# Prompt attention: a step's scores ahead of its turn on TensorE

## The chip, the cores and the metric

The kernel runs on one core of a Trainium2 chip. The metric is the device time of one execution in microseconds (us); the median of three runs is what counts. One more execution was taken with the hardware profiler, and all rows below are from it.

## The reference

One inference step of a two-layer decoder trunk, for 1024 new prompt tokens and for 8 x 4 sampled tokens. Layer 0 is a Conformer convolution branch, layer 1 differential attention with 16 query heads in 4 groups, each group with one key and value head. The change is in the prompt's part of layer 1, which computes, cut to what matters:

```
def diff_attend(q, k, v, q_pos, k_pos, lam):
    s = jnp.einsum('ntkgch,nskch->nkgcts', q, k, preferred_element_type=jnp.float32) * SCALE
    mask = k_pos[None, :] <= q_pos[:, None]
    s = jnp.where(mask, s, -jnp.inf)
    p = jax.nn.softmax(s, axis=-1)
    a = p[:, :, :, 0] - lam * p[:, :, :, 1]
    return jnp.einsum('nkgts,nskv->ntkgv', a, v.astype(jnp.float32))
```

Each head has two maps (c = 0, 1) with keys of 64 numbers each; their softmaxes are subtracted, and the difference weighs values of 128 numbers. All is float32; a product of two float32 tensors is made of three matmuls on parts (high by high, high by low, low by high).

## The kernel before

The program is a row of stages, each a block in which every engine has its own instruction list, written out by hand in Python; engines wait for each other on semaphores only. Nothing plans or reorders: the order of the calls in the source is the order of an engine's queue. The stage of interest is the prompt attention (lines 1570 to 1955).

Its unit is a score tile: 128 queries by up to 512 keys, for both maps, in two banks of PSUM. A head has 8 query blocks; the first four have one unit each (128, 256, 384 and 512 keys), the last four two units each (512 keys, and the rest of 128 to 512). That makes 12 units, and so 12 steps, a head (`UNITS`), 48 a group of 4 heads (`NU`), 192 in all. Below, step 0 to step 11 count within a head. The last unit of a query block is masked on its diagonal.

Step y does on each engine the newest unit's work and that of units some steps older (`LAG = 6`):

- TensorE (`step`, L1724): `turn` of unit y - 6, `scores` of unit y, then parts of `values` (those of `VALUES`, which fall on steps 1, 2, 3, 6, 7, 8 and 9 of the next head) and `total`, eight matmuls of one column at steps 1 and 7. In the first step of a group (`late`) the scores stand behind the values.
- `scores` (L1664) waits until the exponentials of unit y - 2 are done, since the two sets of two banks take turns, and at a new group also for the new keys' low part (`k_ready`).
- `turn` (L1687) transposes 1 to 4 blocks of 128 x 128 of the finished difference `p` into a bank of PSUM. It waits for GpSimd's sum of the two maps (`comb_done`) and, as two banks take turns, for VectorE's low part of the group two units before (`lo_done`).
- VectorE: `maxes` of unit y (L1855), `coefficients` of the block before (L1859 to L1879), `lo` of unit y - 6 (L1888: the low part of the turned group).
- ScalarE: `hi` of unit y - 6 (L1793: the turned group copied as high part), then `exp` of unit y (L1777, two maps), for wide blocks `weight` (L1782), and at steps 4 and 10 the finished head's output (L1800, L1802). It makes the values' high part at step 10 of a group's first head.
- GpSimd: `join` of a block (L1928 to L1935: both maps scaled and added) and, once a group, the values' low part (L1919).

The steps are written out once ahead of a loop over groups, once in its body, and once behind it (L1738 to L1744).

Of the kernel before, what the change touches and what calls it, by code (L numbers as in the profile page):

```python
# [134 lines left out]
def build(nc, a, o):  # L135

    ctx = ExitStack()
    with ctx:
        def sem(name):

            return ctx.enter_context(nc.semaphore(name))
# [308 lines left out]
        with nc.Block() as block:  # L450
            @block.sync
            def _(sp):
                sp.dma_start(small[:, :], a["c_small"]).then_inc(consts_in, 16)
                for t in range(QT):
                    sp.dma_start(xin[:, t, :], a["x_prompt"][0, t * P:(t + 1) * P, :]).then_inc(x_in[t][0], 16)
                sp.dma_start(xin[0:NS_TOK, QT, :], a["x_sample"].rearrange("b t d -> (b t) d")).then_inc(x_in[QT][0], 16)
                for r, name, n in ((C_NG1, "norm_g", 16), (C_FNG, "final_norm_g", 8), (C_DWB, "conv_dw_b", 16),
                                   (C_LNG, "conv_ln_g", 16), (C_LNB, "conv_ln_b", 16), (C_SUB, "attn_subln_g", 1)):
                    v = a[name] if name == "final_norm_g" else a[name].rearrange("l d -> (l d)")
                    sp.dma_start(vecs[r:r + n, :], v.rearrange("(k p) -> k p", p=P)).then_inc(vec_in, 16)  # L460
                for i, name in enumerate(("attn_lambda_q1", "attn_lambda_k1", "attn_lambda_q2", "attn_lambda_k2")):
                    sp.dma_start(lamv[:, i, :], a[name]).then_inc(lam_in, 16)
                sp.dma_start(dwin[:, :], a["conv_dw_w"][0]).then_inc(dw_in, 16)
                sp.dma_start(ptab[:, :], a["page_table"].rearrange("(o b) p -> o (b p)", o=1)).then_inc(lam_in, 16)
                for s, kind in ((0, 0), (1, 1)):
                    sp.dma_start(raw[s][:, :, :], conv_src(0, kind)).then_inc(raw_in[s], 16)
                sp.wait_ge(xe_act, NXT)
                sp.wait_ge(xe_dve, NXT)
                sp.wait_ge(Norm.std_ready, 1)
                sp.dma_start(stg[:, :, :], st_src).then_inc(st_loaded, 16)  # L470
                sp.dma_start(res_d[0], Y[:, :, :]).then_inc(res_out[0], 16)
# [140 lines left out]
        class OutProj:  # L612
# [3 lines left out]
            y = [sem(f"y_done{s}") for s in range(2)]  # L616
# [975 lines left out]
        def due(y, top, steps):  # L1592

            return [(j, steps[y - UNITS * j]) for j in range(min(y, top - 1) // UNITS + 1) if y - UNITS * j in steps]

        def tile_of(y):

            j, r = divmod(y, UNITS)
            return (QT * j + r, 0) if r < 4 else (QT * j + 4 + (r - 4) // 2, r % 2)
# [5 lines left out]
        def tgroups(x):  # L1605

            j, i = divmod(x, QT)
            first = 12 * j + (i if i < 4 else 4 + 2 * (i - 4))
            return [(first + n, 4 * n, min(4, i + 1 - 4 * n)) for n in range(i // 4 + 1)]

        def parts(x):

            return 1 if x % QT < 4 else 2

        def unit_of(x, n):

            return tgroups(x)[n][0]
# [5 lines left out]
        def width(x, n):  # L1623
            return min(512, P * (x % QT + 1) - 512 * n)

        def score_ap(x, n, c):
            return ps[:, 2 * (unit_of(x, n) % 2) + c, 0:width(x, n)]
# [11 lines left out]
        with nc.Block() as block:  # L1639
# [22 lines left out]
            @block.tensor  # L1662
            def _(pe):
                def scores(g, x, n):  # L1664
                    j, i = divmod(x, QT)
                    s, w, u = j % 2, width(x, n), unit_of(x, n)
                    if x % NX in (0, 4) and n == x % NX // 4:
                        pe.wait_ge(k_ready, 2 * (g + x // NX) + n + 1)
                    if i == 0:
                        pe.wait_ge(qlo_ready, GH * g + j + 1)  # L1670
                    if u >= 2:
                        pe.wait_ge(exp_done, 2 * NU * g + 2 * (u - 2) + 2)
                    dst = [score_ap(x, n, c) for c in range(2)]
                    masked = n == parts(x) - 1
                    for m, (ql, kr) in enumerate(((qhi, khi), (qhi, klo), (qlo, khi))):
                        for c in range(2):
                            rows_ = slice(HD * c, HD * c + HD)
                            mm = pe.matmul(dst[c], ql[s][rows_, i * P:(i + 1) * P], kr[rows_, 512 * n:512 * n + w],
                                           start=m == 0, stop=m == 2 and not masked)
                            if m == 2 and not masked:  # L1680
                                mm.then_inc(s_done, 1)
                    if masked:
                        for c in range(2):
                            pe.matmul(dst[c][:, w - P:w], identb[:, :], causalb[:, :], start=False, stop=True  # L1684
                                      ).then_inc(s_done, 1)

                def turn(g, y):  # L1687
                    x, n = tile_of(y)
                    tg, b0, nb = tgroups(x)[n]
                    pe.wait_ge(comb_done, NX * g + x + 1)  # L1690
                    if tg >= 2:
                        pe.wait_ge(lo_done, NU * g + tg - 1)
                    for b in range(b0, b0 + nb):
                        mm = pe.transpose(ps[:, 4 + tg % 2, (b - b0) * P:(b - b0 + 1) * P],  # L1694
                                          p0[x % QT][:, b * P:(b + 1) * P], ident)
                    mm.then_inc(tg_done, 1)

                def values(g, j, half, blocks):

                    nb = 4 + 4 * half  # L1700
                    if blocks[0] == 0:
                        if half == 0:
                            pe.wait_ge(v_ready, g + j // GH + 1)
                        pe.wait_ge(lo_done, NU * g + UNITS * j + (4 if half == 0 else UNITS - 1))
                        if j >= 1:
                            pe.wait_ge(ssq_done, 2 * (GH * g + j - 1) + half + 1)
                    if half == 1 and blocks[0] == 4:
                        pe.wait_ge(lo_done, NU * g + UNITS * j + UNITS)
                    for b in blocks:
                        c0 = max(0, b - 4 * half) * P  # L1710
                        for n, (v, at_) in enumerate(((vhi, aThi), (vhi, aTlo), (vlo, aThi))):
                            mm = pe.matmul(ps[:, 6 + half, c0:512], v[:, b, :], at_[half][:, b, c0:512],
                                           start=b == 0 and n == 0, stop=b == nb - 1 and n == 2)
                    if blocks[-1] == nb - 1:
                        mm.then_inc(pv_done, 1)

                def total(g, j, half):
                    pe.wait_ge(oev, 2 * (GH * g + j) + half + 1)
                    for q in range(4):
                        mm = pe.matmul(ps[:, 6 + half, q:q + 1], osq[:, q * P:(q + 1) * P], ones[:, 0:1],  # L1720
                                       start=True, stop=True)
                    mm.then_inc(n_done, 1)

                def step(g, y, top):  # L1724
                    late = y % NU == 0
                    if 0 <= y - LAG < top:
                        turn(g, y - LAG)
                    if y < top and not late:
                        scores(g, *tile_of(y))
                    for h, part in due(y, top, VALUES):  # L1730
                        values(g, h, *part)
                    if y < top and late:
                        scores(g, *tile_of(y))
                    for h, half in due(y, top, TOTALS):
                        total(g, h, half)

                pe.wait_ge(consts_r, 2)
                for y in range(PRE):  # L1738
                    step(0, y, NU)
                with pe.Fori(0, NG - 1) as g:  # L1740
                    for y in range(PRE, NU + PRE):
                        step(g, y, 2 * NU)
                for y in range(PRE, NU + TAIL):
                    step(NG - 1, y, NU)  # L1744
# [700 lines left out]
```

## Time and profile before

| | us |
|---|---|
| median of 3 runs (lowest, highest) | 2291.86 (2287.47, 2294.62) |
| the profiled execution's own time | 2293.91 |
| its span, first to last instruction | 2292.1 |
| TensorE busy in the span | 2099.7 |
| VectorE, ScalarE, GpSimd busy | 1162.6, 1003.0, 1303.4 |
| the prompt attention, about | 1372 to 1872 |

Busy time of TensorE is from its instructions' start to a modelled end, so that instructions overlap: a busy TensorE is not one at its peak. Its clock has two levels, and a granted clock of 0.50 is the lower one. A wait is idle time of an engine ahead of an instruction, put down to the instruction that released it last.

### The profile page before, as it was taken

What the parts mean: (1) busy time and instruction counts of PE and PEld (TensorE: products, weight loads), DVE (VectorE), ACT (ScalarE), POOL (GpSimd) and SP (SyncE); (2) the same over time, 40 slices, a digit from 0 to 9 for tenths busy, and PEclk for the clock granted to TensorE, in tenths of its full rate; (3) what the DMA queues carried; (4) which work ended last, traced back from release to release, by engine and by line L of the source; (5) the groups of instructions that cost most, each with busy time, mean ns of one, the idle gap of its engine ahead of it and who ended that gap; (6) DMA issues with size and microseconds to landing.
All of it is one profiled execution on the core that took longest, in us unless ns stands there. A gap on an engine that the chain in (4) does not pass through costs nothing. (4 is left out here: it accounts for less than half of the span.)

```text
span 2292.1 us, 36790 instructions
## 1 busy us (share of the span) xinstructions
PE 2099.7 (92%) x12977; PEld 1915.8 (84%) x12977; DVE 1162.6 (51%) x2104; ACT 1003.0 (44%) x2070; POOL 1303.4 (57%) x879
## 2 busy tenths in 40 slices
PE   5999999999959998999999988888898887998998
PEld 5999999999958998999999976666666666667998
DVE  4799999999484004222100016766667653436001
ACT  5565656566342112111221137777677762324111
POOL 3699999999484234444312238777777751225232
PEclk7999999999889998999999997988888888998999
DMA  7121112121333213333432230010000018862221
GB/s 259 39 65 57 51 55 63 56 65 56 103 132 103 65 55 134 107 104 106 124 100 94 92 121 29 20 38 19 28 19 19 1 37 245 262 202 65 68 81 76
DMA packets 183364, 195.73 MB, mean 85 GB/s; under 512 B 12074, under 2 KB 147699, under 8 KB 182611
## 3 DMA queue, kind: packets, MB, share of 16 engines
q1 hardware_dynamic: 183232, 194.12, 27.1%
q8 instruction: 65, 1.06, 0.2%
q14 instruction: 67, 0.55, 0.1%
HBM read 145.46 MB, written 47.63 MB: 84 GB/s over the span
## 5 line engine op out<-in xcount | busy, mean ns | idle before, releaser
L258 PE MATMUL ps<-Hhi,w_hi 128*128 128x352 f32 x2064 | 670.1, 325 | 8.7 <-POOL w_lo L238 8.6
L258 PE MATMUL ps<-Hlo,w_hi 128*128 128x352 f32 x2064 | 664.0, 322 | 0.0
L258 PE MATMUL ps<-Hhi,w_lo 128*128 128x352 f32 x2064 | 663.5, 321 | 0.0
L238 POOL TENSOR_TENSOR w_lo<-w_raw,w_hi 128x1024 fp32r<-128x1024 f32 x116 | 290.0, 2501 | 586.0 <-ACT w_hi L234 586.0
L234 ACT ACTIVATE w_hi<-w_raw 128x1024 fp32r<-128x1024 f32 x116 | 122.5, 1057 | 649.9 <-PE ps L258 363.1
L258 PEld LDWEIGHTS ps<-Hhi,w_hi 128*128 128x128 f32 x2064 | 389.1, 189 | 11.7 <-issue 11.6
L258 PEld LDWEIGHTS ps<-Hlo,w_hi 128*128 128x128 f32 x2064 | 389.9, 189 | 0.0
L258 PEld LDWEIGHTS ps<-Hhi,w_lo 128*128 128x128 f32 x2064 | 388.9, 188 | 0.0
L997 POOL TENSOR_TENSOR pool_acc<-pool_acc,prod 128x512 f32<-128x512 f32 x224 | 321.8, 1437 | 28.5 <-POOL pool_acc L997 1.4
L1777 ACT ACTIVATE p<-ps,stats 128x512 f32<-128x512 f32 (+3 forms) x384 | 220.7, 585 | 112.6 <-DVE stats L1855 72.2
L1855 DVE TENSOR_REDUCE stats<-ps 128x1 f32<-128x512 f32 (+3 forms) x384 | 195.5, 550 | 113.3 <-PE ps L1684 80.3
L909 ACT ACTIVATE prod<-u_pairs,dw_pair_sums 128x512 f32<-128x512 f32 x240 | 162.2, 716 | 123.7 <-POOL pool_acc L997 80.4
L1935 POOL TENSOR_TENSOR p<-p,p 128x128 f32<-128x128 f32 (+7 forms) x128 | 181.9, 1421 | 10.7
L1077 DVE SCALAR_TENSOR_TENSOR ps<-U,dww,ps 128x512 f32<-128x512 f32 (+1 forms) x240 | 178.7, 745 | 0.0
L627 PE MATMUL ps<-Ghi,w_hi 128*128 128x352 f32 x672 | 149.5, 331 | 30.6 <-DVE Glo L736 13.6
L701 DVE TENSOR_TENSOR Y<-ps,xres 128x1056 f32 x16 | 20.1, 1258 | 291.5 <-PE ps L627 291.3
L1087 DVE SCALAR_TENSOR_TENSOR ps<-U,dww,ps 128x512 f32<-128x512 f32 x224 | 167.3, 747 | 1.1
L1694 PE MATMUL ps<-small,p 128*128 128x128 f32 x576 | 113.3, 312 | 40.3 <-DVE aTlo L1888 40.0
L627 PE MATMUL ps<-Glo,w_hi 128*128 128x352 f32 x672 | 147.6, 328 | 0.0
L627 PE MATMUL ps<-Ghi,w_lo 128*128 128x352 f32 x672 | 146.9, 327 | 0.0
L627 PEld LDWEIGHTS ps<-Ghi,w_hi 128*128 128x128 f32 x672 | 116.9, 193 | 33.7 <-issue 17.3
L1694 PEld LDWEIGHTS ps<-small,p 128*128 128x128 f32 x576 | 77.0, 163 | 64.4 <-DVE aTlo L1888 44.4
(270 smaller groups left out, 3570.2 us busy)
## 6 DMA issues: line engine op xcount, KB each, us to landing
w_raw<-conv_w_in SPq DMA_DIRECT2D x48, 512.0 KB, 3.8
w_raw<-attn_w_in SPq DMA_DIRECT2D x40, 512.0 KB, 4.9
kpage<-cache_k SPq DMA_DIRECT2D x64, 256.0 KB, 2.9
vpage<-cache_v SPq DMA_DIRECT2D x64, 256.0 KB
res<-Y SPq DMA_DIRECT2D x2, 4224.0 KB, 17.7
gate<-sg SPq DMA_DIRECT2D x16, 528.0 KB, 5.2
sgl<-gate SPq DMA_DIRECT2D x16, 528.0 KB, 3.5
xres<-res SPq DMA_DIRECT2D x16, 528.0 KB, 3.7
```

Source lines behind the costliest of these rows:

```text
L234: act.activation(whi[s][:, :, :], raw[s][:, :, :], ACT.Copy).then_inc(w_hi, 1)
L238: pool.tensor_tensor(wlo[s][:, :, :], raw[s][:, :, :], whi[s][:, :, :].bitcast(F32), ALU.subtract).then_inc(w_lo, 1)
L258: mm = pe.matmul(ps[:, 3 * dst + c, 0:CH], w[:, k, :], r(k)[:, c * CH:(c + 1) * CH], start=start and k == 0 and w is whi[s] and r is rhs_h ...
L627: mm = pe.matmul(ps[:, 3 * d + c, 0:CH], w[:, kk % KD, :], r[:, kk, c * CH:(c + 1) * CH], start=(kk == 0 and w is wh and r is Ghi), stop=( ...
L909: act.activation(prod[r % 4][:, :], us[j % 2][:, q:q + HALF], ACT.Copy, scale=dws[:, j, q:q + 1]).then_inc(prod_ready, 1)
L997: pool.tensor_tensor(pacc[j % 2][:, :], pacc[j % 2][:, :], prod[r % 4][:, :], ALU.add).then_inc(prod_used, 1)
L1077: dve.scalar_tensor_tensor(out=acc[0][:, 0:n], in0=uk, scalar=wk, in1=acc[0][:, 0:n], op0=ALU.mult, op1=ALU.add).then_inc(a_tap, 1)
L1087: dve.scalar_tensor_tensor(out=acc[1], in0=uk, scalar=wk, in1=acc[1], op0=ALU.mult, op1=ALU.add).then_inc(b_tap, 1)
L1694: mm = pe.transpose(ps[:, 4 + tg % 2, (b - b0) * P:(b - b0 + 1) * P], p0[x % QT][:, b * P:(b + 1) * P], ident)
L1777: act.activation(dst[:, 512 * n:512 * n + width(x, n)], score_ap(x, n, c), ACT.Exp, bias=stat(x, peak), accum_out=stat(x, total)).then_inc ...
L1855: dve.tensor_reduce(stat(x, N_NM + 2 * c + n), score_ap(x, n, c), AX.X, ALU.max, negate=True).then_inc(mx_done, 1)
L1935: pool.tensor_tensor(a[:, 0:w], a[:, 0:w], b[:, 0:w], ALU.add).then_inc(comb_done, 1)
```

## The change

On TensorE, in each step of the prompt attention, the call of `scores` now stands ahead of that of `turn`. Values and totals follow both as before. The step that begins a new group of heads (`late`) keeps its order: turn, values, scores.

```diff
                 def step(g, y, top):
                     late = y % NU == 0
+                    if y < top and not late:
+                        scores(g, *tile_of(y))
                     if 0 <= y - LAG < top:
                         turn(g, y - LAG)
-                    if y < top and not late:
-                        scores(g, *tile_of(y))
                     for h, part in due(y, top, VALUES):
                         values(g, h, *part)
                     if y < top and late:
```

The other engines' lists are the same, word for word. On TensorE, at step 11 of a head and step 0 of the next, there stood before (L1694 are transposes, L1678 score matmuls, L1684 the mask; `a_ready` tells that GpSimd's sum is done, `aT_lo` that VectorE's low part is, `exp_done` that the exponentials are):

```order
L1692 REGISTER_ALU [waits a_ready]
L1694 MATMUL ps<-small,p_4_8867 128x128 [waits aT_lo]
L1672 REGISTER_ALU
L1678 MATMUL ps<-khi,qhi_8846 128x512 [waits exp_done]
L1678 MATMUL ps<-khi,qhi_8846 128x512
L1678 MATMUL ps<-klo,qhi_8846 128x512 x2
L1678 MATMUL ps<-khi,qlo_8848 128x512 x2
L1684 MATMUL ps<-causal_mask,ident_mask 128x128 x2
L1690 REGISTER_ALU
L1692 REGISTER_ALU [waits a_ready]
L1694 MATMUL ps<-small,p_5_8868 128x128 [waits aT_lo]
```

At the same place, step 11 and the first rows of step 0, there stands now:

```order
L1672 REGISTER_ALU
L1678 MATMUL ps<-khi,qhi_8846 128x512 [waits exp_done]
L1678 MATMUL ps<-khi,qhi_8846 128x512
L1678 MATMUL ps<-klo,qhi_8846 128x512 x2
L1678 MATMUL ps<-khi,qlo_8848 128x512 x2
L1684 MATMUL ps<-causal_mask,ident_mask 128x128 x2
L1692 REGISTER_ALU [waits a_ready]
L1694 MATMUL ps<-small,p_4_8867 128x128 [waits aT_lo]
L1670 REGISTER_ALU
L1672 REGISTER_ALU [waits qlo_ready]
L1678 MATMUL ps<-khi,qhi_8845 128x128 [waits exp_done]
```

The one-block turn has moved behind the scores of its step, and the next scores follow it where a four-block turn stood.

At step 1, also on TensorE, where the scores are followed by the first values (L1712), there stood before:

```order
L1692 REGISTER_ALU [waits a_ready]
L1694 MATMUL ps<-small,p_5_8868 128x128 [waits aT_lo]
L1694 MATMUL ps<-small,p_5_8868 128x128
L1672 REGISTER_ALU
L1678 MATMUL ps<-khi,qhi_8845 128x256 [waits exp_done]
L1678 MATMUL ps<-khi,qhi_8845 128x256
L1678 MATMUL ps<-klo,qhi_8845 128x256 x2
L1678 MATMUL ps<-khi,qlo_8847 128x256 x2
L1684 MATMUL ps<-causal_mask,ident_mask 128x128 x2
L1703 REGISTER_ALU
L1712 MATMUL ps<-aThi_8851,vhi 128x512 [waits ssq_copied,aT_lo,v_ready]
```

and now, in the same step:

```order
L1672 REGISTER_ALU
L1678 MATMUL ps<-khi,qhi_8845 128x256 [waits exp_done]
L1678 MATMUL ps<-khi,qhi_8845 128x256
L1678 MATMUL ps<-klo,qhi_8845 128x256 x2
L1678 MATMUL ps<-khi,qlo_8847 128x256 x2
L1684 MATMUL ps<-causal_mask,ident_mask 128x128 x2
L1692 REGISTER_ALU [waits a_ready]
L1694 MATMUL ps<-small,p_5_8868 128x128 [waits aT_lo]
L1694 MATMUL ps<-small,p_5_8868 128x128
L1703 REGISTER_ALU
L1712 MATMUL ps<-aThi_8851,vhi 128x512 [waits ssq_copied,aT_lo,v_ready]
```

The two-block turn now stands between the scores and the values.

## Rows read from the trace of the kernel before

**Rows 1.** Busy time by stretches: stretch, length, busy us (instructions) by engine, clock, DMA.

```profile
1372.00:1872.00 500.00, 436.58 (x2705) 316.71 (x2703) 341.12 (x1086) 372.15 (x1177) 384.48 (x394) 0.86 0.06 20
1576.90:1584.90 8.00, 5.72 (x44) 3.59 (x44) 6.21 (x22) 7.00 (x23) 6.82 (x7) 0.97 0.00 1
1584.90:1593.30 8.40, 8.40 (x44) 6.77 (x43) 3.98 (x16) 5.16 (x17) 7.02 (x9) 0.62 0.00 1
1593.30:1598.20 4.90, 4.11 (x33) 2.53 (x31) 4.23 (x13) 4.29 (x12) 4.73 (x5) 1.00 0.34 105
1598.20:1607.60 9.40, 9.40 (x65) 7.37 (x63) 6.71 (x22) 7.18 (x26) 5.49 (x7) 1.00 0.00 1
```

**Rows 2.** Waits, 1372 to 1872: who <- whom, us in all, times, longest.

```profile
DVE stats L1855 <- PE ps L1684: 76.5, 48, 3.9
PE ps L1694 <- DVE aTlo L1888: 37.8, 60, 1.2
ACT aThi L1793 <- PE ps L1694: 12.8, 18, 1.2
PEld ps L1712 <- POOL vlo L1919: 7.8, 4, 2.2
PE ps L1678 <- DVE klo L1339: 5.2, 3, 1.7
```

**Rows 3.** Timeline of TensorE, steps 10 to 1: start, us, instruction [idle <- releaser].

```profile
1576.93 0.62 PE L1694 MATMUL ps<-small,p 128*128 128x128 f32 x4
1577.48 0.50 PE L1678 MATMUL ps<-khi,qhi 64*128 64x512 f32 x2
...
1581.10 0.66 PE L1694 MATMUL ps<-small,p 128*128 128x128 f32 x4 [1.00 <-DVE aTlo L1888]
1581.68 0.33 PE L1678 MATMUL ps<-khi,qhi 64*128 64x128 f32 x2
...
1582.71 0.44 PE L1694 MATMUL ps<-small,p 128*128 128x128 f32 x2 [0.26 <-DVE aTlo L1888]
1583.96 0.39 PE L1678 MATMUL ps<-khi,qhi 64*128 64x256 f32 x2 [0.81 <-ACT p L1777]
```

**Rows 4.** Timeline of ScalarE, the exponentials of steps 9, 10 and 11.

```profile
1577.63 0.58 ACT L1777 ACTIVATE p<-ps,stats 128x384 f32<-128x384 f32 x1 [1.27 <-DVE stats L1859]
...
1580.84 0.21 ACT L1777 ACTIVATION_READ_ACCUMULATOR p<-ps,stats 128x1 f32 x1
...
1583.71 0.20 ACT L1777 ACTIVATION_READ_ACCUMULATOR p<-ps,stats 128x1 f32 x1
```

**Rows 5.** Timeline of VectorE, step 10: two maxima, and the low part.

```profile
1578.48 1.29 DVE L1855 TENSOR_REDUCE stats<-ps 128x1 f32<-128x512 f32 x2 [0.25 <-PE ps L1678]
...
1580.35 0.69 DVE L1888 TENSOR_TENSOR aTlo<-ps,aThi 128x512 fp32r<-128x512 f32 x1
```

**Rows 6.** Timeline of TensorE, step 6 of the same head.

```profile
1597.03 0.33 PE L1694 MATMUL ps<-small,p 128*128 128x128 f32 x1 [0.56 <-DVE aTlo L1888]
1597.29 0.50 PE L1678 MATMUL ps<-khi,qhi 64*128 64x512 f32 x2
1597.63 0.39 PE L1678 MATMUL ps<-klo,qhi 64*128 64x512 f32 x2
1597.86 0.40 PE L1678 MATMUL ps<-khi,qlo 64*128 64x512 f32 x2
```

**Rows 7.** Timeline of ScalarE, step 4: group copy, end of the exponentials.

```profile
1595.26 0.59 ACT L1793 ACTIVATE aThi<-ps 128x512 fp32r<-128x512 f32 x1
...
1596.97 0.22 ACT L1777 ACTIVATION_READ_ACCUMULATOR p<-ps,stats 128x1 f32 x1
```

**Rows 8.** Busy time by stretches: two spells at half clock.

```profile
1550.40:1560.50 10.10, 9.66 (x48) 7.53 (x47) 5.14 (x21) 6.63 (x21) 8.68 (x9) 0.50 0.00 1
1584.50:1591.20 6.70, 6.70 (x31) 5.64 (x30) 3.39 (x15) 4.14 (x13) 5.78 (x7) 0.50 0.00 1
```

**Rows 9.** Timeline of TensorE, step 1 of a group's second head.

```profile
1651.66 0.80 PE L1712 MATMUL ps<-aThi,vhi 128*128 128x512 f32 x1 [1.60 <-POOL vlo L1919]
```

## The prediction, made before the changed kernel ran

> **What bounds the kernel now.** First the busy table by stretches [rows 1]: the prompt attention runs from about 1372 to 1872 us, 500 us of the span, and in it no engine is full: TensorE 436.58 us (at a mean granted clock of 0.86), GpSimd 384.48, ScalarE 372.15, VectorE 341.12. There are 16 heads of 12 steps there, so one head costs some 31 us. The next four rows cut the head of 1576.9 to 1607.6 in four, and this is what the reader is to see: TensorE is solid from 1584.9 to 1593.3 (8.40 of 8.40 us, steps 1 to 3) and from 1598.2 to 1607.6 (9.40 of 9.40, steps 6 to 9), and has holes from 1576.9 to 1584.9 (5.72 of 8.00, steps 10, 11, 0, 1) and from 1593.3 to 1598.2 (4.11 of 4.90, steps 4 to 6). The solid stretches are bound by TensorE, so an order of the same instructions is worth nothing there. What the change can win or lose lies in the two stretches with holes, some 13 us of each head.
>
> Then the list of waits [rows 2]. Before a turn TensorE sat idle 37.8 us, 60 times, for VectorE's low part of an older group (L1888, which frees the bank). That is the wait which scores, now ahead of the turn, no longer stand behind. VectorE in turn waits 76.5 us for scores that end in a masked block: it stands in a ring of scores, maxima, exponentials and, two steps on, scores again into the same banks.
>
> Last the order of time in the two stretches. At the turn of step 0 TensorE waits 1.00 us until the low part (L1888) of 1580.35 ends at 1581.04 [rows 3, 5]; but the scores behind it need the exponentials of two steps before, and the last of those ends at 1580.84 + 0.21 = 1581.05 [rows 4]. So this hole is not opened by going ahead: both releases come within 0.01 us. At step 1 the turn is free at 1582.71 and the scores wait another 0.81 us for the exponentials that end at 1583.71 + 0.20 = 1583.91 [rows 3, 4]. Steps 4 to 6 are alike: at step 6 the turn waits 0.56 us until 1597.03, and the exponentials end at 1596.97 + 0.22 = 1597.19 [rows 6, 7].
>
> **The change part by part.** Nothing is added or removed; no DMA, no semaphore and no other engine's queue changes. In each step with both, 4, 3, 2 or 1 transposes move from ahead of 6 to 8 score matmuls to behind them (and still ahead of the values). Three things follow.
>
> (1) Scores come earlier by the turn's time: 0.58 us for four blocks (1581.10 to 1581.68), 0.26 for one (1597.03 to 1597.29) [rows 3, 6]; nothing where they wait for the exponentials in any case. The first stretch, by hand from these rows: the values of step 9 end at 1576.93 in both orders. Scores of step 9 had already come 0.6 earlier and their maxima with them; the group copied on ScalarE ahead of that step's exponentials is now turned after the scores and is copied by about 1576.9, so these exponentials start 0.6 earlier too (1577.0 in place of 1577.63 [rows 4]). Scores of step 10 start at 1576.93 in place of 1577.48 [rows 3], their maxima follow, ScalarE is free 0.6 earlier, and the exponentials of step 10 end at 1580.4 in place of 1581.05; the low part at 1580.35 [rows 5], behind maxima and coefficients that come earlier, moves by 0.55. The maxima of step 11 and then its exponentials end at 1583.35 in place of 1583.91. Scores of step 0 start at 1580.5 in place of 1581.68, over 1 us earlier, but on this nothing waits. Scores of step 1, bound by the exponentials of step 11, start at 1583.40 in place of 1583.96: gain 0.56.
>
> (2) The turn then stands between the scores and the values. Its two blocks of step 1 took 0.44 us inside a hole that is there anyway (1582.71, ahead of the 0.81 us of waiting [rows 3]); now they come after the scores and push the first values back by about 0.37. Of 0.56 remain 0.19 us at the entry to the solid stretch, and that stretch carries it to its end. In steps 4 to 6 the same sum: scores of step 3 come 0.7 earlier (0.19 and the turn that stood ahead of them), but the copy of that step's group, 0.59 us like that of 1595.26 [rows 7], now waits for the later turn and ends some 0.3 after the first maximum, so that the exponentials of step 3 gain 0.41; those of step 4, by the same two terms, 0.35; so scores of step 6 start 0.39 earlier (1596.90 for 1597.29), and the turn of one block, 0.26 us and till now in the hole of 0.56, follows them: the values of step 6 come 0.13 us earlier. The solid stretch carries this to step 9. An ordinary head so gains 0.13 us.
>
> (3) Other heads. In the second head of each group the first values wait for GpSimd's low part of the values: TensorE is idle 1.60 us until it goes on at 1651.66 [rows 9]; 7.8 us in 4 waits [rows 2]. That chain starts with VectorE's coefficients of step 9, which come 0.5 us earlier, and the turn hides in the wait: gain 0.5 at the entry, 0.44 at the end. At the three starts of a new group, scores of step 0 wait for the keys' low part (5.2 us in 3 waits [rows 2]) and their order against the turn is unchanged; exponentials of step 11 come 0.6 us earlier, but the turn of step 1 runs at half clock there, about 0.65 us, behind the scores: 0. At the tail the last exponentials come 0.5 us earlier. Sum: 8 heads x 0.13 + 4 x 0.44 + 3 x 0 + 0.5 = 3.3 us.
>
> (4) The granted clock. In each head it falls to half (1.2 GHz) around the entry to the first solid stretch: 0.50 from 1550.4 to 1560.5 in one head and from 1584.5 to 1591.2 in the next [rows 8], each time after the steps with holes, and it comes back in step 2 or 3. If it comes back at the same time although the values start 0.19 us sooner, the 0.19 us more are worked at half speed and half the gain is lost. Since 12 of the heads gain ahead of such a spell, I take 2 us of the 3.3.
>
> (5) The junctions. Values straight into scores, and turns straight into values, do not occur in the trace of before. The nearest rows are turn into scores, where the first pair of score matmuls takes 0.34 us to the next (1597.29 to 1597.63) and the second 0.23 (1597.63 to 1597.86) [rows 6]: 0.11 us is lost after a junction. Either new junction may lose this too or save it; over 5 steps in TensorE's solid stretches and 16 heads that is 0.11 x 5 x 16 = 9 us either way. One junction is exchanged for another of the same kind (weights of another shape behind running matmuls), so I take 0, and keep plus and minus 9.
>
> The profiled execution took 2293.91 us (span 2292.1), 2.05 above the median 2291.86. 2293.91 - 2 = 2291.9 for an execution like it, and 2290 against the median.
>
> The trace shows ScalarE waiting for a turn ahead of a group copy 12.8 us in 18 waits [rows 2], with the exponentials behind it. The Trainium skill (PSUM — Partial Sum Buffer, section "Engine vs sequencer instructions") says that ScalarE's, VectorE's and GpSimdE's queues are strict FIFO, and that TensorE's matmuls start and complete in program order. Those waits agree. By that rule taken alone every group copy would hold up the exponentials behind it by the turn's delay, in every step: this speaks against the change, and is the first rival, priced from rows below.
>
> **The rivals.**
> - Slower: the group copy on ScalarE becomes what the exponentials wait for. After the scores, the first maximum takes 0.65 us (1.29 for two [rows 5]); turn and copy take 0.58 + 0.59 = 1.17 [rows 3, 7]. So where the scores do not come earlier, since the exponentials of two steps before bind them (as at step 1), the next exponentials start 0.5 us later. If this stays at one step in each of the two stretches with holes, it is 2 x 16 x 0.5 = 16 us, at one of them 8; I put 12: 2304. It decides as soon as the copy ends after the maxima by more than the scores came earlier (0.58). For it: ScalarE is busy 7.00 of 8.00 us in the first stretch [rows 1]. Against: that ScalarE is behind anyway there, and gains as soon as its first exponentials do.
> - Slower: longer spells at half clock. The turn used to fill a hole; now scores and turn of step 0 run together and TensorE is then idle in one piece of 1.5 us, from 1581.9 to 1583.4. The spells read here last 10.1 and 6.7 us [rows 8]. If half the heads had 10.1 where they have 6.7, the 3.4 us more of solid work at half speed cost 1.7 us each: 8 x 1.7 = 14 us, 2305.
> - Faster: the same the other way. Scores of step 0 come over 1 us earlier and the holes of steps 10 to 0 are more even; if 8 spells of 10.1 became 6.7, 14 us go, and with the 3.3 of the walk it is 2277; the junctions' 9 us alone give 2281. I put 2279.
> - Nothing at all: both releases coincide and the walk's 0.13 us is within what I can read. Then 2292; it lies with the forecast.
>
> **How the numbers follow.** A measurement of this kernel can tell about 0.3% from no change, here 6.9 us: below 2285 is faster, above 2298.7 slower. Forecast (with nothing at all) 0.54, at 2290, its own range 2285 to 2297; faster 0.25 at about 2279; slower by the copy 0.11 and by the clock 0.10, at 2304 and 2305. To hold 8 in 10 the range reaches into both: 2278 to 2303.
>
> **What would show it.** Right: the idle time before turns for L1888 falls from 37.8 us to under 15, and the idle time of TensorE moves to before the scores, for the exponentials; exponentials in steps 10, 11 and 4 start 0.3 to 0.6 us earlier after the values of the step before; the time from one head to the next stays near 30.7 us, and within 0.3 of it. Wrong: ScalarE's waits for the turn (L1793 for L1694) rise from 12.8 to 40 us or more and the stage gets longer (first rival); the mean granted clock of the stage moves from 0.86 by 0.02 or more (the clock's rivals); TensorE's solid steps 6 to 9 take another time than 9.40 us (the junctions).

## The result and the profile after

The changed kernel is 1.1% faster: 2266.5 us median of 4 runs (2259.9 to 2269.5) beside 2291.9 of the kernel before, a ratio of 0.9887 [0.987, 0.9903]. That is 25.4 us, where 2290 was forecast. It lies on the side to which the prediction gave 0.25, and outside its range. One of the four executions of e10 (below) took 9157.55 us and is left out of every figure here. The profiled execution took 2265.3 us (span 2263.5); its mean granted clock over the span is 0.941, before it was 0.931.

The busy table of the kernel after, by stretches (stretch, length, busy us and instructions of PE, PEld, DVE, ACT, POOL, granted clock, DMA share, GB/s). The first row is the stage without its tail, the next four are the same head as in the four rows of before [rows 1], divided at nearly the same places, the last is a stretch at half clock in the head ahead of it:

```profile
1372.00:1842.00 470.00, 403.75 (x2701) 299.17 (x2698) 341.21 (x1083) 371.92 (x1174) 384.41 (x394) 0.89 0.07 22
1567.30:1574.50 7.20, 4.75 (x41) 3.10 (x41) 5.56 (x18) 6.86 (x23) 6.33 (x6) 1.00 0.00 1
1574.50:1580.30 5.80, 5.80 (x49) 4.79 (x46) 4.76 (x18) 4.92 (x18) 5.18 (x7) 1.00 0.00 1
1580.30:1584.80 4.50, 3.69 (x30) 2.33 (x30) 3.68 (x13) 4.50 (x13) 4.42 (x5) 1.00 0.00 0
1584.80:1594.10 9.30, 9.30 (x64) 7.26 (x64) 7.25 (x23) 7.15 (x26) 8.22 (x11) 1.00 0.17 56
1541.90:1552.00 10.10, 9.24 (x43) 7.95 (x45) 4.43 (x17) 6.49 (x23) 8.92 (x10) 0.50 0.00 1
```

From the first values of the stage to the end of the 15th head's it is 445.3 us, before 473.0 (PE timeline). The rows of the head say where most of that is: steps 1 to 3 are solid in both kernels, 8.40 us before [rows 1] and 5.80 now. The two rows do not hold the same instructions (44 and 49 of TensorE); from the first value of step 1 to the last of step 3, 45 in both, it is 1584.66 to 1593.54, 8.88 us, before, and 1574.56 to 1580.28, 5.72 us, now (PE timeline). The clock is 1.00 there now; before, it was 0.50 in most of that stretch [rows 8]. The stretches with holes became shorter too, but by little: from the end of step 9's values to the first values of step 1 from 7.57 to 7.22 us, and steps 4 to 6 from 4.64 to 4.48 (PE timeline; the rows of before reach up to 0.24 us into the solid stretch). The last row shows that such spells are not gone everywhere.

TensorE's idle time in the stage did not fall: it is 500 - 436.58 = 63.4 us before [rows 1] and 470 - 403.75 = 66.3 now, with 2705 and 2701 instructions. What fell, by 32.8 us, is the time in which it is busy.

The waits of the kernel after, 1372 to 1842 (who <- whom, us in all, times, longest), the ones that answer to [rows 2]:

```profile
ACT aThi L1793 <- PE ps L1694: 62.2, 64, 2.8
PE ps L1678 <- ACT p L1777: 52.0, 57, 2.2
DVE stats L1855 <- PE ps L1684: 43.6, 45, 3.1
PEld ps L1712 <- POOL vlo L1919: 5.7, 4, 1.9
PE ps L1694 <- DVE aTlo L1888: 4.3, 5, 1.0
```

The wait before the turn is nearly gone (37.8 to 4.3), TensorE's idle time stands before the scores, for the exponentials (52.0), and VectorE waits less for scores (76.5 to 43.6). ScalarE waits five times as long for the turn as before (12.8 to 62.2), and that cost nothing that shows: its exponentials of steps 10 and 11 end some 0.5 us earlier all the same (see "The signs" below).

**Where the time lies.** The profiled executions differ by 2293.9 - 2265.3 = 28.6 us. Of the 16 heads, three start a new group, four are the second head of one (the first of them opens the stage), the last is the tail's, and eight are ordinary. Reading each head's length from the end of one head's step-9 values to the end of the next head's (PE timeline), the eight ordinary heads take 247.9 us before (30.74 to 31.36 each) and 222.7 after; 25.2 us, nearly all of the difference. Before, all eight hold a spell, a stretch at half clock; after, two do (30.16 and 31.23 us) and six don't (26.81 to 27.08). The three group starts and the three second heads behind them take 202.9 and 202.2 us together; all six hold a spell in both kernels.

### The profile page after: what moved, and what is told of

Its sections match the earlier page's. It is cut to its first block and busy times, and to the rows that moved or that the text cites. A ratio compares the mean times of both kernels' runs of the same rounds, so it can differ in the third digit from the quotient of the medians.

```text
span 2263.5 us, 36790 instructions
## 1 busy us (share of the span) xinstructions
PE 2064.8 (91%) x12977; PEld 1896.3 (84%) x12977; DVE 1162.0 (51%) x2104; ACT 1003.6 (44%) x2070; POOL 1305.0 (58%) x879
## 5 line engine op out<-in xcount | busy, mean ns | idle before, releaser
L1678 PE MATMUL ps<-khi,qhi 64*128 64x512 f32 (+3 forms) x384 | 92.8, 479 | 66.3 <-ACT p L1777 52.6
L1339 DVE TENSOR_TENSOR klo<-kraw,khi 128x512 fp32r<-128x512 f32 x8 | 6.2, 790 | 245.0 <-ACT khi L1334 235.9
```

## The experiments

Below, "scores first" is the changed order and "turn first" that of before; a step is the number modulo 12 in its head. A spell is a stretch at half clock by the trace's record of the granted clock. The table gives each kernel against the kernel before (2291 us), the ordinary heads with a spell, all half-clock time from the first values of the stage to the end of the last head's, and the mean clock from 1394 to 1810 us. The last three columns are from one profiled execution each. Some kernels have extra matmuls ("fill") whose result nothing reads: they write into a bank that the next matmuls overwrite.

| kernel | median us | ratio [95%] | spells in 8 ordinary heads | at half clock, us | clock |
|---|---|---|---|---|---|
| before | 2291.9 | 1 | 8 | 139.4 | 0.86 |
| after | 2266.5 | 0.9887 [0.987, 0.9903] | 2 | 102.5 | 0.89 |
| e1_holes | 2276.0 | 0.9937 [0.9915, 0.996] | 5 | 122.4 | 0.88 |
| e2_others | 2286.4 | 0.9971 [0.9954, 0.9987] | 6 | 144.1 | 0.85 |
| e4_turn16 | 2264.0 | 0.9882 [0.9863, 0.9901] | 3 | 102.4 | 0.89 |
| e5_fill | 2267.8 | 0.9893 [0.9874, 0.9912] | 1 | 74.4 | 0.92 |
| e11_fill_small | 2282.2 | 0.9962 [0.9945, 0.9979] | 4 | 111.0 | 0.88 |
| e10_fill_step7 | 2309.7 | 1.0094 [1.0065, 1.0123] | 7 | 140.5 | 0.86 |
| e8_before_fills | 2256.9 | 0.9857 [0.984, 0.9873] | 1 | 33.4 | 0.97 |
| e9_after_fills | 2243.7 | 0.9797 [0.978, 0.9813] | 0 | 23.9 | 0.98 |
| e6_t16_fill0 | 2255.4 | 0.9846 [0.983, 0.9863] | 1 | 77.8 | 0.92 |
| e7_t16_fills | 2242.8 | 0.9803 [0.9781, 0.9825] | 0 | 23.8 | 0.98 |
| e12_t16_fills2 | 2242.4 | 0.981 [0.9767, 0.9854] | 0 | 13.7 | 0.99 |

Two theories stood against each other. The clock theory: the new order took spells away, and these are most of the gain. The order theory: scores really come earlier than the walk said, and the clock only follows.

**e5_fill: the clock without the order.** The order of before, and six 512-column matmuls ahead of the scores of step 0, behind its turn, in the stretch with holes:

```diff
+                    if i == 0:
+                        for c in range(2):
+                            rows_ = slice(HD * c, HD * c + HD)
+                            for again in range(3):
+                                pe.matmul(ps[:, 2 * (u % 2) + c, 0:512], qhi[s][rows_, i * P:(i + 1) * P],
+                                          khi[rows_, 0:512], start=True, stop=True)
```

> The kernel before, all turns first, with one thing added: at step 0 of each head TensorE does six more matmuls of 512 columns into the two banks that the scores of that step overwrite at once (0.7 us of work in the hole that the trace shows after these scores; results unchanged). Clock theory: TensorE works more, the spells in ordinary heads go, and a kernel with more work is faster: 8 heads x 1.6 to 3.1 us, 2267 to 2280. Rival, the spells do not hang on the holes of step 0: 2292, or up to 16 x 0.3 = 5 us slower, 2297.

Measured: 23.4 us faster, for more work in the same order. The busy table of e5_fill (columns as above), the two stretches of the same head that answer to steps 10 to 1 and 1 to 3:

```profile
1565.90:1573.40 7.50, 5.71 (x47) 3.64 (x46) 5.86 (x18) 6.66 (x21) 6.36 (x7) 1.00 0.00 1
1573.40:1579.30 5.90, 5.90 (x49) 4.79 (x48) 4.48 (x17) 5.20 (x18) 5.32 (x6) 1.00 0.00 1
```

and its PE timeline in the first of these (start, us, instruction, idle before it and its releaser; lines of this kernel, in which L1679 is the fill, L1684 scores, L1700 the turn):

```profile
1569.94 0.66 PE L1700 MATMUL ps<-small,p 128*128 128x128 f32 x4 [1.01 <-DVE aTlo L1897]
1570.53 0.98 PE L1679 MATMUL ps<-khi,qhi 64*128 64x512 f32 x6
1571.34 0.23 PE L1684 MATMUL ps<-khi,qhi 64*128 64x128 f32 x2
1571.84 0.39 PE L1700 MATMUL ps<-small,p 128*128 128x128 f32 x2
1572.81 0.39 PE L1684 MATMUL ps<-khi,qhi 64*128 64x256 f32 x2 [0.58 <-ACT p L1786]
```

The turn still waits 1.01 us at step 0, as before [rows 3]; the fill eats into the later holes, 0.58 us for 0.81 ahead of the scores of step 1, and none for 0.26 ahead of its turn. Up to the first values TensorE is busy 5.72 of 7.51 us, where it was 5.29 of 7.57 (PE timeline). Steps 1 to 3 take 5.90 us with the clock at 1.00. So 0.81 us of matmuls in that place (1570.53 to 1571.34) takes the spell out of seven of the eight ordinary heads, and that alone is worth about as much as the whole change. The Trainium skill (Perfetto Trace Analysis, "Matmul Optimizations") says that the matmul engine scales its power with use, and that matmuls should therefore run back to back; this run agrees in kind, the changed kernel does not (its heads without a spell are less busy, see step (4) below).

**e10_fill_step7 and e11_fill_small: controls.** e10 puts the same six matmuls into the solid stretch, e11 two of them at step 0:

```diff
-                    if i == 0:
+                    if i == 5 and n == 1:       # e10: step 7
...
-                            for again in range(3):
+                            for again in range(1):       # e11
```

> Control to the fill of step 0: the kernel before, with the same six matmuls of 512 columns ahead of the scores of step 7, inside the stretch where TensorE is solid, instead of in the hole of step 0. If the fill helped because it lies in the holes that precede the spells, it only costs here: 16 x 0.7 = 11 us, about 2302, spells in every head as before. If more work of TensorE helps wherever it stands, 2268 to 2280. If any change of a head's length shifts the holes against the clock and so frees some heads, in between, with spells gone in some ordinary heads.

> The kernel before with a third of the fill at step 0: two matmuls of 512 columns, 0.23 us. If the spells hang on how much TensorE does in the holes, some ordinary heads keep theirs: between 2268 and 2291, near 2283. If a small push is enough to break the repetition (a head with a spell is followed at the same distance by the next), nearly all gain: 2268.

Measured: e10 is some 19 us slower, at the clock of before (0.86), with a spell in seven of eight ordinary heads. Its six matmuls cost 0.70 us a head directly (steps 6 to 9 take 10.34 us for 9.64), 11 us in 16 heads, as expected. The profiled execution, 2303.58 us, agrees with the 2302 expected; two others took 2309.7 and 2312.31, and why is not shown. e11 is 9 us faster with four spells left of eight, where about 2283 was expected if the spells hang on how much is filled. So it is not extra work as such, nor a fill at any place, but one in the stretch with holes, and more of it took away more spells.

**e1_holes and e2_others: the order in a part of the steps.** e1 has scores first in steps 10, 11, 0 and 1 alone, e2 in all but these:

```diff
+                    ahead = y % UNITS in (10, 11, 0, 1)       # e2: not in
+                    if ahead and y < top and not late:
+                        scores(g, *tile_of(y))
...
-                    if y < top and not late:
+                    if not ahead and y < top and not late:
```

> Scores ahead of the turn in steps 10, 11, 0 and 1 alone; turn first in the other eight steps, as before. Clock theory (most of the gain is spells at half clock that no longer come, because the holes of steps 10 to 1 are smaller and lie otherwise): ordinary heads lose their spells as with the whole change, time 2266 to 2275, half-clock heads 9 or fewer of 14. Rival, order alone (each step gains its bit, the clock only follows): only the first stretch's 0.35 us a head, 16 x 0.35 = 6 us, time about 2286, a spell in every head.

> Scores ahead of the turn in steps 2 to 9; turn first in steps 10, 11, 0 and 1, as before. Clock theory: the holes of steps 10 to 1 stay as they were, so a spell in every head, and only the 0.21 us of steps 6 to 9 and the 0.16 of steps 4 to 6 are gained, 16 x 0.37 = 6 us: 2286. Rival, order alone: it takes the larger part of the change's 25 us, 2275 or less. Should spells vanish here too, then it is where a head's work falls in time, and not the holes themselves, that decides them.

Measured: 15 and 5 us faster, 20 together for the 25.4. Neither theory is borne out whole. e1 lies at the edge of the clock theory's range (2266 to 2275), but 11 of 14 heads hold a spell where it had 9 or fewer. e2 lies on the clock theory's number (2286), but two ordinary heads lost their spell, where it had one in every head; its text gave that as the sign that a head's place in time decides. e2 gains with no less half-clock time than before (144.1 for 139.4), so some of the gain is order alone. In e1 the ordinary heads alternate; its busy table, steps 10 to 3 of two successive ones:

```profile
1544.10:1557.50 13.40, 10.61 (x85) 7.80 (x86) 10.13 (x35) 11.85 (x38) 11.80 (x13) 1.00 0.00 1
1571.90:1588.80 16.90, 14.79 (x86) 11.23 (x87) 10.15 (x35) 12.22 (x38) 13.97 (x16) 0.70 0.00 1
```

The same list of instructions on every engine, once at 1.00 and once with a spell that makes it 3.5 us longer. So the order of instructions in a head doesn't by itself decide whether it has a spell. Nor does the size of the holes: two ordinary heads of e2 come to their first values in 7.53 and 7.52 us, with TensorE busy for 5.15 and 5.16 (PE timeline), and a spell starts behind the first, at 1451.4, and none behind the second. What else does, where the head falls in time or what the head before it did, no run here settles.

**e8_before_fills and e9_after_fills: the order with most spells gone.** Both orders, with three fills: that of step 0, twelve matmuls ahead of the scores of a new group (where the keys' low part is waited for), and six ahead of the first values of a group (where the values' low part is; there the wait for `ssq_done` moves ahead of the fill):

```diff
+                        if half == 0 and j % GH == 0:
+                            q1 = qhi[(j + 1) % 2]
+                            for again in range(6):
+                                pe.matmul(ps[:, 6, 0:512], q1[0:HD, 0:P], khi[0:HD, 0:512], start=True, stop=True)
...
+                def fill_ahead_of_keys(g, y):
+                    x, n = tile_of(y)
+                    pe.wait_ge(exp_done, 2 * NU * g + 2 * (unit_of(x, n) - 2) + 2)
+                    for again in range(12):
+                        pe.matmul(ps[:, 2 * (unit_of(x, n) % 2), 0:512], vhi[:, 0, :], vhi[:, 0:4, :],
+                                  start=True, stop=True)
...
+                    ahead = False       # e8; True in e9
```

> The kernel before (all turns first) with matmuls that change no result in three holes: the six of step 0 in each head, twelve of 512 columns at a new group's step 0 ahead of the wait for the keys' low part, and six at step 1 of a group's second head ahead of the wait for the values' low part. Clock theory: no head has a spell at half clock; the eight heads that still had one with the fill of step 0 alone get 2.5 to 3 us shorter: about 2245. Rival, those heads' spells come from something else than the holes: 2268 as with one fill, or slower by the 6 us of extra work, 2274.

> The changed kernel (scores ahead) with the same three fills. If neither order has spells, this run against the one before it shows what the order alone is worth at the same clock: heads without a spell took 27.68 us with turns first and 26.85 with scores first, 0.83 us a head, so 13 us less than the kernel before with fills: about 2232. Rival, the change's whole 25 us are the order's own and the clock merely follows: 25 less, 2220; rival, all of it is the clock: no difference, 2245.

Measured: 2256.9 and 2243.7, the 13 us apart that were expected. The clock in the stage is 0.97 and 0.98, but not the same in both: 33.4 us at half clock with the turn first, 23.9 with scores first. Heads without a spell in either kernel compare like with like: seven ordinary heads take 27.65 to 27.89 us turn first and 26.81 to 27.11 scores first, 0.81 less on average, or 6.5 us in eight; the three group starts take 30.72 to 30.74 and 29.70 to 29.72, 3.1 us less together. That makes about 10 us of order; what of the other 3 is order and what clock is not shown. Both kernels came out 12 us above the clock theory's number, and in both two second heads kept a spell.

**e4, e6, e7, e12: what is left.** In steps 1 and 6, which have values, the turn fits in the hole ahead of the scores. e4 takes scores first except there; e6 adds the fill of step 0, e7 all three fills, e12 twelve for six matmuls ahead of a group's first values:

```diff
+                    ahead = y % UNITS not in (1, 6)
...
-                            for again in range(6):
+                            for again in range(12):       # e12
```

> Scores ahead of the turn except in steps 1 and 6, where the turn stays first and so lies in the hole ahead of the scores instead of between scores and values. If the walk of the prediction is right on these two turns, an ordinary head gains 0.37 us at step 1 and 0.26 at step 6 on top: 8 x 0.63 + 8 x 0.26 = 7 us, 2259 against 2266. Rival: the turn at step 1 waits for its low part longer than the scores do, or the clock's spells come back in heads that have lost them (1.6 to 3.2 us a head): 2266 to 2280.

> Scores ahead of the turn except in steps 1 and 6, and the fill of step 0 alone. Clock theory: the three or four ordinary heads that still had a spell without the fill lose it, 1.5 to 3 us each: 2257. Rival, the fill is on the path here since scores of step 0 come early: 2268 or more.

> Scores ahead of the turn except in steps 1 and 6, and all three fills. Clock theory and the walk's two turns together: no spells, and 0.23 us a head less than with scores ahead in all steps (26.62 against 26.85): 4 us under that kernel with fills, about 2228. Rival, the turns at steps 1 and 6 gain nothing once the clock is full: the same as it, 2232.

> Scores ahead except in steps 1 and 6, all three fills, the one ahead of the values' low part twice as long (twelve matmuls in place of six, 2.6 us in a wait of 1.6 to 2.2). Clock theory: the one or two heads that still had a spell lose it, 6 us, and at most 4 x 0.5 us is overshot: about 2239 against 2243. Rival, the longer fill holds up GpSimd's chain or the values: 2245 or more.

Measured: e4 2264.0, 2.5 us under the changed kernel where 7 were expected, with intervals that overlap; its ordinary heads without a spell take 26.59 to 26.88 us, about 0.2 less than at the same places in the changed kernel. The PE timeline of e4 at step 1 (columns as above):

```profile
1813.86 0.41 PE L1694 MATMUL ps<-small,p 128*128 128x128 f32 x2 [0.26 <-DVE aTlo L1891]
1815.04 0.39 PE L1678 MATMUL ps<-khi,qhi 64*128 64x256 f32 x2 [0.77 <-ACT p L1780]
1815.68 0.48 PE L1712 MATMUL ps<-aThi,vhi 128*128 128x512 f32 x1
```

The turn costs nothing there, as the prediction's second step supposed; but behind the scores it costs little either (below). e6 landed on the expectation. e7 missed its 2228 by 15 us; two of its second heads kept a spell, as in e9. e7 and e9 can't be told apart, and e12 not from e7; e12 is 3 us over its 2239, and its longer fill holds back the first values of the second heads, 10.78 or 10.79 us after the end of step 9's for 9.71 to 9.73 in e7, the rival that its text named. These three are the fastest of all, 2.0% under the kernel before and some 24 us under the changed one, at 0.98 to 0.99 of the full clock in the stage. e12's ordinary heads take 26.60 to 26.87 us, the second heads of the first two groups 33.1 and 33.3. The clock has little more to give; what keeps the second heads long is open.

## Why the prediction was wrong

**Step (4), the granted clock, failed.** It read two spells of before, saw them behind the stretches with holes in each head, and took it that they would stay and only halve a gain. They went from six of the eight ordinary heads, and there the same instructions of steps 1 to 3 take 5.72 us for 8.88. Had each of the eight gained 0.81 us of order and kept its spell, they would have given 6.5 us; they gave 25.2, so 18.7 are the clock's. In the six other heads the order's gain was eaten by longer spells: 61.4 us at half clock before, 75.1 after. So of the 25.4 us some 10 to 13 are order (e8 to e9) and the other 12 to 15 clock (what the ordinary heads gained, less what the six others lost), a split that rests on two pairs of runs and not on one.

e5 shows that more work in the stretch with holes removes spells. How the change removed them stays open, and not by the same route as far as the rows go: in the head of the changed kernel TensorE is not busier up to the first values but less, 4.77 of 7.22 us (66%) for 5.29 of 7.57 (70%), with one idle piece of 1.56 us, and no spell follows. So "longer spells by a longer hole", the second rival, had its hole and, in the ordinary heads, not its spell (in the six others the spells did get longer), and hole size alone, which the rivals on the clock were argued from, isn't the rule. The third rival named the right direction, "more even holes", but sized it by shortening eight spells by 3.4 us, 14 us; that spells can go altogether wasn't among the cases, nor that a head then gains the whole price of its spell, 3.1 to 4.2 us (27.08 beside 30.16 and 31.23). Nor does a longer spell cost half of what it is longer: before, the ordinary heads with the longer spell of [rows 8] take at most 0.6 us more than those with the shorter (31.36 beside 30.74), where 1.7 was put.

**Step (1), the walk, was right.** It said when steps would come, counted from the end of step 9's values, at full clock. The PE timeline of the kernel after, from step 10 to step 1, and step 6:

```profile
1567.27 0.50 PE L1678 MATMUL ps<-khi,qhi 64*128 64x512 f32 x2
1568.15 0.66 PE L1694 MATMUL ps<-small,p 128*128 128x128 f32 x4
...
1570.96 0.33 PE L1678 MATMUL ps<-khi,qhi 64*128 64x128 f32 x2 [0.89 <-ACT p L1777]
1571.57 0.61 PE L1694 MATMUL ps<-small,p 128*128 128x128 f32 x4
1573.74 0.38 PE L1678 MATMUL ps<-khi,qhi 64*128 64x256 f32 x2 [1.56 <-ACT p L1777]
1574.41 0.39 PE L1694 MATMUL ps<-small,p 128*128 128x128 f32 x2
1574.56 0.48 PE L1712 MATMUL ps<-aThi,vhi 128*128 128x512 f32 x1
...
1583.78 0.50 PE L1678 MATMUL ps<-khi,qhi 64*128 64x512 f32 x2 [0.66 <-ACT p L1777]
1584.68 0.33 PE L1694 MATMUL ps<-small,p 128*128 128x128 f32 x1
1584.76 0.48 PE L1712 MATMUL ps<-aThi,vhi 128*128 128x512 f32 x1
```

and the ends of the exponentials of steps 10 and 11 in its ACT timeline:

```profile
1570.69 0.22 ACT L1777 ACTIVATION_READ_ACCUMULATOR p<-ps,stats 128x1 f32 x1
1573.48 0.20 ACT L1777 ACTIVATION_READ_ACCUMULATOR p<-ps,stats 128x1 f32 x1
```

From 1567.27, step 1's scores come after 6.47 us (forecast 1583.40 - 1576.93 = 6.47), step 0's after 3.69 (3.57), the exponentials of step 10 end after 3.64 (3.47), those of step 11 after 6.41 (6.42). A chain of waits walked holds to 0.2 us where the clock is the same.

**Step (2), the turn behind the scores, was put too dear.** It was put at 0.37 us at step 1 and 0.26 at step 6, from rows where scores follow it. Where values follow, the rows above have 1574.41 to 1574.56, 0.15 us, and 1584.68 to 1584.76, 0.08. So step 1 gains 0.3 us (7.52 turn first at full clock in e2, 7.51 in e5, to 7.22), not 0.19, and steps 4 to 6 gain 0.16 (4.64 to 4.48) where the turn was to cost their gain and more. That e4 won only 2.5 us agrees.

**Step (3), the other heads, was right at the entries.** From the end of step 9's values to the first values, the second heads went from 10.11 or 10.12 us to 9.67 or 9.69 (0.43 to 0.45; forecast 0.5 at the entry) [rows 9], the group starts from 10.20 to 10.13 (forecast 0). Behind the entries the sum had nothing for the group starts; at full clock the order gives them 1.0 us in all (e8 to e9), and in the changed kernel their longer spells ate it.

**Step (5), the junctions, taken as 0, gave about 0.36 us a head.** The solid steps 6 to 9 went from 9.64 to 9.42 us (0.22), steps 1 to 3 at full clock from 5.87 (e5, e8) to some 5.73 (0.14): 5.8 us in 16 heads, within the plus and minus 9, but against the first paragraph, by which order is worth nothing in a solid stretch. With step 1 (0.3) and steps 4 to 6 (0.16) this makes the 0.8 us of order in an ordinary head, where the sum had 0.13. The PE timeline of before, step 8 to step 9 of one head:

```profile
1605.60 0.60 PE L1694 MATMUL ps<-small,p 128*128 128x128 f32 x4
1606.13 0.45 PE L1678 MATMUL ps<-khi,qhi 64*128 64x384 f32 x2
1606.95 0.36 PE L1712 MATMUL ps<-aThi,vhi 128*128 128x256 f32 x1
1607.67 0.62 PE L1694 MATMUL ps<-small,p 128*128 128x128 f32 x4
```

and that of after, the same steps of the head of the rows above:

```profile
1592.09 0.45 PE L1678 MATMUL ps<-khi,qhi 64*128 64x384 f32 x2
1592.94 0.61 PE L1694 MATMUL ps<-small,p 128*128 128x128 f32 x4
1593.30 0.36 PE L1712 MATMUL ps<-aThi,vhi 128*128 128x256 f32 x1
1594.11 0.50 PE L1678 MATMUL ps<-khi,qhi 64*128 64x512 f32 x2
```

One whole step, from turn to turn before, takes 1607.67 - 1605.60 = 2.07 us, and from scores to scores now 1594.11 - 1592.09 = 2.02. The turn became cheaper, 0.53 us to the scores behind it before and 0.36 to the values now, and scores and values take 0.12 us more between them.

**The signs.** The idle time before turns fell below 15 (4.3), as said. The exponentials of step 10 end 0.48 us earlier than before (3.64 for 4.12 after the end of step 9's values) and those of step 11 0.57 (6.41 for 6.98) [rows 3, 4], as said. Steps 6 to 9 left their time, the sign of the junctions. The head's length left its 30.7 us, which refuted the forecast, and the clock's move of 0.03 (0.86 to 0.89) was the sign for the clock's rivals; both were named. The sign of the first rival came as well, 62.2 us of ScalarE's waits for the turn, but its other half, a longer stage, did not. The rule of the Trainium skill that was quoted for it (PSUM — Partial Sum Buffer, "Engine vs sequencer instructions": strict FIFO queues) agrees with these waits; the step from "waits" to "makes the ring later" was the wrong one. With scores first the exponentials come earlier, as the numbers above show, and ScalarE waits for a turn in time that it gained.

## What to carry to other kernels

Where the trace shows a granted clock that falls in every turn of a loop, price that as a term of its own: what a turn of the loop would take at full clock, from the same instructions in a stretch that has it, times the number of turns, and hold "all spells go" as a case, for small moves in the holes ahead of them can do it. It can be tried cheaply: matmuls that nothing reads, put in the stretch where TensorE waits anyway, took more from this kernel than they cost, and put in a solid stretch they cost. And a rising wait of an engine off the critical path is no price until a row shows what it makes late.

## What the hardware showed that was not expected

- 0.81 us of matmuls with no use, in the stretch with holes of a 31 us head, made the kernel 23.4 us faster (0.9893 [0.9874, 0.9912]); a third of it 9 us faster (0.9962 [0.9945, 0.9979]).
- Two neighbouring heads with one list of instructions ran at 1.00 and with a spell (e1, 13.40 and 16.90 us for steps 10 to 3), and two with the same holes as well (e2). What decides it stays open.
- Transposes that stand ahead of 128-row value matmuls cost 0.08 us for one, 0.15 for two and 0.36 for four; ahead of 64-row score matmuls 0.26 for one and 0.53 or 0.58 for four [rows 3, 6].
